# Normalised tokens of a decoder layer: transposes on TensorE, or turned tokens from the host with the root mean square applied behind the products

## The edit

The host passes the tokens a second time, turned, so that the model width lies on the partitions (`x_turned`, `meta_turned`, `rows_turned`), and the norm weights as columns (`g_turned`). VectorE multiplies the turned tiles by the norm weights, ScalarE and VectorE split them from SBUF, and TensorE no longer transposes tokens. The untransposed tokens are still loaded, in a ring of three buffers, for the sums of squares. The inverse root is applied behind the products: for queries, values and gates as the scale of the copy out of PSUM; for keys it is needed along the columns, so ten single transposes (`turn_rows`) bring it into PSUM as a row on all partitions; VectorE copies that row to `rstd_row`, multiplies the rope tables by it, and multiplies each keys b bank by it in PSUM (`scale_b`). The order of loads and of the queues in unit 0 changes with it, and the load of the residual rows moves from unit 3 to the end of the units.

```diff
@@ -59,8 +59,8 @@
 RAW, RING = 3, 4
 GATE_RAW = RAW + 2
 EARLY = 4
-LOADS_BEHIND = {1: (0, 1), 3: (2,), 5: (3,)}
-SPLITS_BEHIND = {0: (0, 1), 2: (2,), 3: (3,)}
+LOADS_BEHIND = {0: (0,), 1: (1,), 2: (2,), 4: (3,)}
+SPLITS_BEHIND = {1: (1,), 2: (2,), 3: (3,)}
...
@@ -156,7 +156,8 @@
 FIRST_PRODUCTS = [P_V, P_V + 1, P_V + 2, P_KA, P_KB, P_V + 3, P_KA + 1, P_KB + 1, P_V + 4, P_KA + 2, P_KB + 2, P_V + 5, P_Q, *range(P_V + 6, PRODUCTS)]
 TOKENS_FOR = {P_KA: 3, P_KB: 3, P_KA + 1: 6, P_KB + 1: 6, P_KA + 2: 8, P_KB + 2: 8, P_Q: KEY_TILES} | {P_V + t: t for t in range(KEY_TILES)}
-TURN_BEHIND = {P_V: 2, P_V + 1: 3, P_V + 2: 4, P_KA: 5, P_KB: 6, P_V + 3: 7, P_KB + 1: 8, P_V + 4: 9}
+ROWS_BEHIND = {P_V + 2: 0, P_KA + 1: 1, P_KA + 2: 2}
+ROW_TILES = ((0, 4), (4, 7), (7, KEY_TILES))
 ORDER = [(0, p) for p in FIRST_PRODUCTS] + [(u, p) for u in range(1, UNITS) for p in range(PRODUCTS)]
 ORDER += [(UNITS, g) for g in range(GATE_PRODUCTS)]
 PRODUCT_NO = {k: n for n, k in enumerate(ORDER)}
...
@@ -376,7 +392,16 @@
         def load_x(n):
             t = norm_tiles[n]
             src = a["x_rows"] if t == "q" else a["meta_tokens"] if t == "meta" else a["x"][t * P:(t + 1) * P, :]
-            sp.dma_start(x_bufs[n][0:norm_place(t)[1], :], src).then_inc(x_loaded[n], 16)
+            if n >= 3:
+                sp.wait_ge(squared, n - 2)
+            sp.dma_start(x_bufs[n % 3][0:norm_place(t)[1], :], src).then_inc(x_loaded[n % 3], 16)
+
+        def load_turned(n):
+            t = norm_tiles[n]
+            src = a["rows_turned"] if t == "q" else a["meta_turned"] if t == "meta" else a["x_turned"][t]
+            if n >= 6:
+                sp.wait_ge(n_lo_done, 2 * (n - 5) + 2)
+            sp.dma_start(turned_tokens(n), blocks(src) if n else src.rearrange("p (k c) -> p k c", k=KT)).then_inc(xt_loaded[n], 16)
         def load_w(n):
             if n >= N_SLOTS:
...
-        for n in range(1, len(norm_tiles)):
-            if n >= 7 and n < 9:
-                sp.wait_ge(n_turned, 2 * (n - 6) + 2)
-            if n > 1:
-                load_x(n)
+        sp.dma_start(g_turned[:, :], a["g_turned"]).then_inc(g_loaded, 16)
+        for n in range(len(norm_tiles)):
+            load_turned(n)
             for slot in LOADS_BEHIND.get(n, ()):
                 load_w(slot)
-            if n == 6:
+            if n:
+                load_x(n - 1)
+            if n == 5:
                 sp.dma_start(cos[:, :], a["cos_k"]).then_inc(tables, 16)
                 sp.dma_start(sin[:, :], a["sin_k"]).then_inc(tables, 16)
+        load_x(len(norm_tiles) - 1)
         sp.dma_start(o_gain[:, :], a["subln_g"]).then_inc(tables, 16)
         sp.dma_start(cos_q[:, :], a["cos_q"]).then_inc(q_tables, 16)
         sp.dma_start(sin_q[:, :], a["sin_q"]).then_inc(q_tables, 16)
         for n, name in enumerate(("lambda_q1", "lambda_k1", "lambda_q2", "lambda_k2")):
             sp.dma_start(lam_in[:, n, :], a[name].broadcast_to([P, HD])).then_inc(lam_loaded, 16)
-        sp.wait_ge(n_turned, 2)
...
@@ -448,6 +468,8 @@
         for n in EARLY_ROWS[0]:
             load_row_slot(n)
         load_w(FIRST_GATE + 4)
+        sp.wait_ge(kb_scaled, 3 * UNITS)
+        sp.dma_start(rstd_row[:, 0:D], a["x_rows"]).then_inc(rows.x_loaded, 16)
         sp.wait_ge(scored, 3 * len(HEADS) * UNITS)
         load_row_slot(1)
         for n in EARLY_ROWS[1]:
...
@@ -459,18 +481,16 @@
     @block.tensor
     def _(pe):
-        def turn_tokens(n):
-
-            m = norm_place(norm_tiles[n])[1]
-            pe.wait_ge(scaled, n + 1)
-            for half in range(2):
-                if n >= 2:
-                    pe.wait_ge(n_lo_done, 2 * (n - 2) + half + 1)
-                for x in range(4):
-                    kt = half * 4 + x
-                    mm = pe.transpose(ps[:, N_BANKS[n % 2][half], x * P:x * P + m],
-                                      x_bufs[n][0:m, kt * P:(kt + 1) * P], ident[0:m, 0:m])
-                mm.then_inc(n_turned, 1)
+        def turn_rows(g):
+
+            first, end = ROW_TILES[g]
+            pe.wait_ge(rooted, end)
+            if g == 2:
+                pe.wait_ge(row_scaled, 1)
+            for n in range(first, end):
+                m, c = norm_place(norm_tiles[n])[1], key_col(n) - key_col(first)
+                mm = pe.transpose(ps[:, ROW_BANKS[g], c:c + m], rstd_of(n, m).broadcast_to([m, P]), ident[0:m, 0:m])
+            mm.then_inc(row_turned, 1)
         def wait_bank(u, p):
...
@@ -658,18 +675,16 @@
     def _(act):
         def square(n):
             m = norm_place(norm_tiles[n])[1]
-            act.wait_ge(x_loaded[n], 16)
+            act.wait_ge(x_loaded[n % 3], 16 * (n // 3 + 1))
             if n:
                 act.wait_ge(squared, n)
-            act.activation(junk[0:m, :], x_bufs[n][0:m, :], ACT.Square, accum_out=n_ssum[0:m, n:n + 1]).then_inc(squared, 1)
+            act.activation(ps[0:m, SQUARE_BANKS, :].rearrange("p b c -> p (b c)"), x_bufs[n % 3][0:m, :], ACT.Square,
+                           accum_out=n_ssum[0:m, n:n + 1]).then_inc(squared, 1)
         def tokens_high(n):
-            m = norm_place(norm_tiles[n])[1]
             for half in range(2):
-                act.wait_ge(n_turned, 2 * n + half + 1)
-                act.activation(normed(n, 0, half),
-                               ps[:, N_BANKS[n % 2][half], :].rearrange("p (k c) -> p k c", c=P)[:, :, 0:m],
-                               ACT.Copy).then_inc(n_hi_done, 1)
+                act.wait_ge(gained, 2 * n + half + 1)
+                act.activation(normed(n, 0, half), turned_tokens(n)[:, half * 4:half * 4 + 4, :], ACT.Copy).then_inc(n_hi_done, 1)
         def split(n):
             if n >= N_SLOTS:
...
@@ -686,15 +701,16 @@
             if u > 1:
                 act.wait_ge(o_squared, u - 1)
             both = ps[:, product_no(u, P_Q) % 3, 0:2 * P].rearrange("p (b h c) -> p b h c", b=2, c=HD)
-            act.activation(q_raw, both[:, 0], ACT.Copy)
-            act.activation(q_twice[:, 2:4, :, :], both[:, 1].unsqueeze(2).broadcast_to([P, 2, 2, HD]), ACT.Copy).then_inc(q_copied, 1)
+            act.wait_ge(rooted, len(norm_tiles))
+            act.activation(q_raw, both[:, 0], ACT.Copy, scale=rstd_of(KEY_TILES))
+            act.activation(q_twice[:, 2:4, :, :], both[:, 1].unsqueeze(2).broadcast_to([P, 2, 2, HD]), ACT.Copy, scale=rstd_of(KEY_TILES)).then_inc(q_copied, 1)
         def open_gates(g):
             act.wait_ge(gate_done, g + 1)
             act.wait_ge(ka_added, 3 * UNITS)
             dst = rows.gates[g // 2][:, (g % 2) * 4:(g % 2 + 1) * 4, :]
-            act.activation(dst, blocks(ps[:, product_no(UNITS, g) % 3, :]), ACT.Sigmoid).then_inc(gate_copied, 1)
+            act.activation(dst, blocks(ps[:, product_no(UNITS, g) % 3, :]), ACT.Sigmoid, scale=rstd_of(KEY_TILES)).then_inc(gate_copied, 1)
         def copy_keys(u, c):
             j, n = 3 * u + c, K_CHUNKS[c][1]
...
@@ -735,8 +751,9 @@
                 act.wait_ge(valued, 3 * GROUPS * u - GROUPS + 1 + t // TILE_GROUP)
             else:
                 act.wait_ge(zeroed, 3)
+                act.wait_ge(rooted, t + 1)
             act.activation(v[0:m, t, :, 0, :], value_sums(u, t).rearrange("p (b c) -> p b c", c=HD),
-                           ACT.Copy).then_inc(v_hi_done, 1)
+                           ACT.Copy, scale=rstd_of(t, m)).then_inc(v_hi_done, 1)
         def turned_high(u, what, g):
             act.wait_ge(turned, TURN_NO[u, what, g] + 1)
...
@@ -813,14 +830,15 @@
             act.wait_ge(o_summed, u + 1)
             act.activation(o_part[:, 0, :], outs[:, 0, u * P:(u + 1) * P], ACT.Square, accum_out=o_ssum[:, u:u + 1]).then_inc(o_squared, 1)
-        square(0)
-        square(1)
+        split(0)
         for n in range(len(norm_tiles)):
             tokens_high(n)
             for slot in SPLITS_BEHIND.get(n, ()):
                 split(slot)
-            if n + 2 < len(norm_tiles):
...
@@ -960,19 +978,38 @@
     @block.vector
     def _(dve):
-        def scale(n):
+        def gain(n):
             m = norm_place(norm_tiles[n])[1]
-            dve.wait_ge(rooted, n + 1)
-            dve.scalar_tensor_tensor(out=x_bufs[n][0:m, :], in0=x_bufs[n][0:m, :], scalar=n_rstd[0:m, n:n + 1],
-                                     in1=gain[0:m, :], op0=ALU.mult, op1=ALU.mult).then_inc(scaled, 1)
+            dve.wait_ge(xt_loaded[n], 16)
+            for half in range(2):
+                x = turned_tokens(n)[:, half * 4:half * 4 + 4, :]
+                dve.tensor_tensor(x, x, g_turned[:, half * 4:half * 4 + 4].unsqueeze(2).broadcast_to([P, 4, m]), ALU.mult).then_inc(gained, 1)
         def tokens_low(n):
-            m = norm_place(norm_tiles[n])[1]
             for half in range(2):
                 dve.wait_ge(n_hi_done, 2 * n + half + 1)
-                dve.tensor_tensor(normed(n, 1, half),
-                                  ps[:, N_BANKS[n % 2][half], :].rearrange("p (k c) -> p k c", c=P)[:, :, 0:m],
```

(117 more changed lines are left out.)

24 lines of the change are left out of this document (9 added, 15 removed).

## What the kernel has to compute

```python
hn = rmsnorm(h, norm_mix_g[layer])          # h: (1040, 1024)
proj = hn @ w_in[layer]                     # (1024, 8 * 1024)
qa, ka, va, qb, kb, vb, ga, gb = jnp.split(proj, split_idx, axis=-1)
qa, ka = rope(qa), rope(ka)                 # heads of 64
# a: differential attention (softmax, two heads minus lam times each other)
# b: stick-breaking attention (strictly causal, log_sigmoid and a reversed cumsum)
merged = jax.nn.sigmoid(ga) * ua + jax.nn.sigmoid(gb) * ub
h = h + merged @ w_out[layer]
hm = rmsnorm(h, norm_mlp_g[layer])
h = h + jnp.square(jax.nn.relu(hm @ w_up[layer])) @ w_down[layer]
h = rmsnorm(h, norm_final_g)

def rmsnorm(x, g):
    return x * lax.rsqrt(jnp.mean(x * x, axis=-1, keepdims=True) + EPS) * g
```

## Baseline

| | before |
|---|---|
| time, median of 3 runs | 707.39 us (705.89 to 707.60) |
| profiled execution, its slowest core | 705.4 us |
| spans of the 8 cores | 695.2 to 705.4 us |
| TensorE matmul busy | 677.9 us, 96%, 4504 instructions |
| VectorE busy | 507.1 us, 72% |
| ScalarE busy | 393.0 us, 56% |
| GpSimd busy | 102.1 us, 14% |
| DMA | 93.90 MB, 133 GB/s |
| chain of waits | PE 69%, issue 21%, DVE 5%, DMA 2%, ACT 1% |

### One profiled run, no edit

How to read it: one execution, slowest core, us unless ns; L and a number is a source line. 1 busy time by engine, 2 the same in 40 slices (tenths; PEclk the granted TensorE clock), 3 DMA queues, 4 the chain that set the end, 5 groups by cost and what they waited for, 6 DMA issues and landing times.

```text
span 705.4 us, 11412 instructions; the slowest of 8 cores (695.2 to 705.4 us)
## 1 busy us (share of the span) xinstructions
PE 677.9 (96%) x4504; PEld 643.7 (91%) x4504; DVE 507.1 (72%) x709; ACT 393.0 (56%) x601; POOL 102.1 (14%) x104
## 2 busy tenths in 40 slices
PE   4999979999999999999999999999999999999995
PEld 3999879999999999999999999999988887888884
DVE  5877888566756766675676667568688899877773
ACT  5655644554554455455445545544568766766661
POOL 2210140042014004201400420140020100000000
PEclk9999999999999999999999999999998888888887
DMA  8912223015102301510240151023699899999980
GB/s 273 316 44 85 81 71 105 3 32 153 57 2 81 120 11 33 145 34 1 81 123 8 33 144 35 1 81 100 188 320 282 246 268 311 287 297 300 279 263 30
DMA packets 23845, 93.90 MB, mean 133 GB/s; under 512 B 4576, under 2 KB 7648, under 8 KB 18160
## 3 DMA queue, kind: packets, MB, share of 16 engines
q1 hardware_dynamic: 23792, 93.17, 43.7%
HBM read 88.37 MB, written 0.52 MB: 126 GB/s over the span
## 4 chain that ended last, share of the span: by engine, by line
PE 69%; issue 21%; DVE 5%; DMA 2%; ACT 1%; SPq 1%; POOL 0%; POOLq 0%; ACTq 0%
PE banks L546 9%; PE banks L547 9%; PE banks L548 8%; PE banks L526 8%; PE banks L525 8%; PE banks L527 8%; PE banks L604 3%; PE banks L627 2%; PE banks L585 2%; PE banks L586 2%; DVE w_lo L981 1%; DMA w_raw<-in_w_units 1%; PE banks L471 1%; DVE k_stack L999 1%; PE banks L622 1%
## 5 line engine op out<-in xcount | busy, mean ns | idle before, releaser
L546 PE MATMUL banks<-w_lo,hn_hi 128*128 128x256 f32 (+1 forms) x520 | 146.9, 282 | 0.5 <-DVE w_lo L981 0.5
L547 PE MATMUL banks<-w_hi,hn_lo 128*128 128x256 f32 (+1 forms) x520 | 146.3, 281 | 0.0
L548 PE MATMUL banks<-w_hi,hn_hi 128*128 128x256 f32 (+1 forms) x520 | 146.2, 281 | 0.0
L525 PE MATMUL banks<-hn_hi,w_lo 128*128 128x344 f32 (+1 forms) x384 | 124.8, 325 | 0.0
L526 PE MATMUL banks<-hn_lo,w_hi 128*128 128x344 f32 (+1 forms) x384 | 123.3, 321 | 0.0
L527 PE MATMUL banks<-hn_hi,w_hi 128*128 128x344 f32 (+1 forms) x384 | 122.9, 320 | 0.0
L546 PEld LDWEIGHTS banks<-w_lo,hn_hi 128*128 128x128 f32 (+1 forms) x520 | 97.0, 187 | 1.4 <-issue 0.9
L548 PEld LDWEIGHTS banks<-w_hi,hn_hi 128*128 128x128 f32 (+1 forms) x520 | 97.4, 187 | 0.3
L547 PEld LDWEIGHTS banks<-w_hi,hn_lo 128*128 128x128 f32 (+1 forms) x520 | 97.1, 187 | 0.2
L981 DVE TENSOR_TENSOR w_lo<-w_raw,w_hi 128x1024 fp32r<-128x1024 f32 x58 | 73.8, 1276 | 10.4 <-ACT w_hi L680 10.0
L525 PEld LDWEIGHTS banks<-hn_hi,w_lo 128*128 128x128 f32 x384 | 72.2, 188 | 0.0
(11 more groups left out here) (219 smaller groups left out, 1477.9 us busy)
## 6 DMA issues: line engine op xcount, KB each, us to landing
hn_raw<-in_w_rows SPq DMA_DIRECT2D x32, 1024.0 KB, 11.9
w_raw<-in_w_units SPq DMA_DIRECT2D x58, 512.0 KB, 4.4
f_raw<-in_w_rows SPq DMA_DIRECT2D x10, 1024.0 KB, 9.9
att<-in_x SPq DMA_DIRECT2D x6, 512.0 KB, 11.6
rope<-rope SPq DMA_DIRECT2D x64, 43.0 KB, 1.9
first_raw<-in_w_rows SPq DMA_DIRECT2D x2, 1024.0 KB, 6.1
rope<-in_w_units SPq DMA_DIRECT2D x3, 512.0 KB, 6.4
mask<-in_w_units SPq DMA_DIRECT2D x3, 512.0 KB, 5.6
```

The costliest lines, as they stand in the source:

```text
L525: pe.matmul(out, lo(slot, k, P), x_hi, start=(k == 0), stop=False)
L546: pe.matmul(out, x_hi, lo(slot, k % 4, 2 * P), start=(k == 0), stop=False)
L547: pe.matmul(out, x_lo, hi(slot, k % 4, 2 * P), start=False, stop=False)
L548: mm = pe.matmul(out, x_hi, hi(slot, k % 4, 2 * P), start=False, stop=(k == KT - 1))
```

## A guess before measuring

TensorE, busy without a gap, was taken to bound the kernel. Gains of 7.6 and 4 us (11.6), less 4, 1 and 1.5, gave about 5 us off 707.4: predicted 702 us, range 696 to 708.

## Timing with the edit

Slower: a run takes 2.7% more time than it did.

| | before, on the same chip | after |
|---|---|---|
| time, median of 5 runs | 707.60 us (705.89 to 730.74) | 729.37 us (725.61 to 779.79) |
| ratio of the times | | 1.027, 95% interval 1.0234 to 1.0307 |
| profiled execution, span of its slowest core | 705.4 us | 736.9 us |
| TensorE matmul busy | 677.9 us, 4504 instructions | 679.0 us, 4433 |
| VectorE busy | 507.1 us | 522.7 us |

Slower by 2.7%, about 19 us by the ratio, where 5 us less had been forecast. In some executions the cores of one die or of both were granted a lower clock, and the ratios leave these out; the profiled execution of after is one of them (0.81 on all cores from about 70 to 200 us), so lengths behind 70 us are taken from the runs with single edits.

A forecast was written before the change was run, and what follows sets the result against it.

The forecast's parts named there:

- Transposes off TensorE give 7.6 us net: On TensorE's chain: ten token transpose groups of about 0.87 us removed, 8.7 us, less 1.1 us for ten root-row transposes.
- The first product starts 4 us earlier: At the front, first product at 13.19 us: a small gain column and first weight slot suffice, priced at 4 us.
- The row transposes stall TensorE for 4 us and the second weight slot and tiles for 1 us: TensorE's queue, near 20 us: row transposes need tile 3's sum of squares, 4 us; second weight slot and tiles, 1 us.
- VectorE gets about 12 us more work, charged 1.5 us: Three half-microsecond keys b scalings per unit, 12 us in all; room from 200 to 300 us, 1.5 us charged at 90-100 us.
- Slower, 711 us: Late keys b bank release makes TensorE wait about 1 us per unit, plus 8 us front load stall; slower 0.14.

## Afterwards

### Why the prediction was wrong

The main cause of the slowdown is at the front, in unit 0. The tokens are read twice, 4.7 MB more on queues that were already full, so SyncE reaches the first rope swap at 47.2 us instead of 32.0, with 2 MB just issued ahead of it. The swap lands at about 58 us. VectorE stops 13.18 us in its in-order queue at the rope product that needs it, and the low part of the next token tile, behind it in that queue, keeps TensorE idle for 11.4 us. Issuing that one swap ahead of the last bulk loads took the time from 729.37 to 720.49 us; leaving out the second reading, with the swap where it was, gave 718.54 us. Neither reaches the 707 to 710 us of the kernel before: the work on the root row (single transposes on TensorE, and on VectorE the copies, the products with the rope tables and the scaling of keys b) is a second cause beside the reads.

By ratios to the kernel before, times 707 us, the 19 us of loss (1.027) divide as follows, taken out in this order: the late swap 8.8 us (1.027 to 1.0146), the second reading 3.3 us (to 1.0099), all root-row work 9.9 us (to 0.9959), and what is left of the change is a gain of 2.9 us. The intervals of these ratios are 0.0015 to 0.0042 to either side, so a single term is uncertain by some 2 to 4 us. The order matters too. With the second reading taken out first the terms are 10.2 us for it and 1.9 us for the swap's place; only their sum, 12.1 us, stands. With the swap ahead, taking out the root-row work alone gave about 2 us (1.012, one execution) and the second reading alone 3.3 us, but both together 13.2 us: where one is gone, the other holds the stretch from 48 to 70 us, as the waits in the traces suggest. Part of every one of these terms is the clock, which is granted less behind a stop. From 30 to 150 us the shortfall, (1 - granted clock) x length, was 0.2 us before, 4.8 us with only the swap ahead, and 1.2 us with the second reading and the root-row work out too. With the stop in place it was 9.5 us. No run held the clock fixed, so waits and clock are not told apart further.

Step by step:

- **Transposes off TensorE give 7.6 us net.** The 0.87 us of a group was right, the count was not: eight groups stand between the products, 7.0 us, and the other two ran before the first product. Their worth was smaller still. In the kernel with neither the second reading nor the root-row work, TensorE comes to the third keys chunk at 45.6 us, where before had 51.7: 6.1 us, of which 1.9 us were won before the first product. But only 2.2 us of it remain by the end of the units (524.2 against 526.4) and 2.9 us in the time. From the first to the third long GpSimd operation the kernel before took 51.9 us and this one 53.7, with VectorE busy 9.96 of 10 us in both from 90 to 100 us. From the third keys chunk to that third operation 3.7 us are given back: 2.6 us as added idle time of TensorE, which fits a pace set by VectorE but was not tested, and 1.0 us as clock. The forecast took 1.5 us off for that stretch.
- **The first product starts 4 us earlier.** It starts 1.4 to 1.9 us earlier in every changed kernel (11.6 to 12.2 against 13.5 us, means of the cores). The 6.51 us wait for the broadcast gain is gone, and the first weight slot was there early: ScalarE split it at 7.26 us (slowest core). But in VectorE's queue the gain product of the first full turned tile stands ahead of that slot's low part, and VectorE waits 4.43 us for the tile:

```profile
9.26 1.29 DVE L986 TENSOR_TENSOR att<-att,g_turned 128x512 f32<-128x512 f32 x2 [4.43 <-DMA att<-in_x_turned]
```

What was won was lost again by the first keys chunk (26.9 against 25.8). From the first product to there TensorE stood idle 3.9 us in the changed kernel (mean of the cores) and not at all before. The clock took part of it too. Before, transposes ran on TensorE from 9.58 us, and its matmuls followed each other by 0.12 us from 14.3 us on. In the changed kernel TensorE had done nothing before 12.06 us (slowest core), and its matmuls come 0.21 us apart until 20.9 us. Between 14.2 and 20.9 us, less a wait of 1.8 us for the low part of the second weight slot, that is 4.9 us of matmuls that by an estimate from the two spacings would have taken 2.8. The step in the trace of the changed kernel (start us, us, what):

```profile
20.43 0.41 PE L566 MATMUL banks<-w_lo,hn_hi 128*128 128x256 f32 x1
20.64 0.41 PE L567 MATMUL banks<-w_hi,hn_lo 128*128 128x256 f32 x1
...
21.05 0.28 PE L566 MATMUL banks<-w_lo,hn_hi 128*128 128x256 f32 x1
21.17 0.28 PE L567 MATMUL banks<-w_hi,hn_lo 128*128 128x256 f32 x1
```

- **The row transposes stall TensorE for 4 us and the second weight slot and tiles for 1 us, since the tokens come twice.** This is the step that failed. The extra 4.7 MB, 13 us of transfers, were seen and were priced at one place, the sum of squares of token tile 3. The stall before the first row transposes was 1.8 us in the changed kernel (mean of the cores, 0 to 2.8), 0.6 us with only the swap ahead, and 3.1 us with the tokens read once as well, so the second reading is not its only source. The same bytes push back whatever the queue issues behind them, and that list held the partition swap, a small transfer that SyncE issues at its place in program order. Behind those bytes it cost 8.8 us by the ratios (1.027 to 1.0146). The forecast asked which load the new work waits for; it had to ask what stands behind the new loads.
- **VectorE gets about 12 us more work, charged 1.5 us.** The size was right: 522.7 against 507.1 us busy, 15.6 more, with the gain at 685 ns for half a tile and the keys b scaling at 522 ns. The place was wrong. From 200 to 300 us the work is free, as forecast, and leaving out the 21 scalings of units 1 to 7 gave 2 to 3 us in all. But in unit 0 root-row copies, table products and keys b scalings sit in the chain ScalarE, VectorE, TensorE: with the reads single and the swap ahead, ScalarE still waited up to 5.4 us for a scaled bank and TensorE 3.6 us for a late weight split. Taking the root-row work out in all units was worth 9.9 us. Of it the three scalings of unit 0 are 1.7 us and those of units 1 to 7 some 2 to 3 (taken out of other kernels, and each no larger than its uncertainty). The rest, 5 to 6 us, is by difference the row transposes, the copies and the table products. No run divided these, but the traces place much of it at TensorE's wait for the inverse root: with the row work the first keys chunk starts at 28.5 us, without it at 24.6 us.
- **Slower, 711 us, if every unit releases the keys b bank about 1 us later and the front loses 8 us.** The front half of that rival came out, larger, and for another reason. The per-unit half did not: consecutive units are 61.71 us apart before and 61.72 to 61.74 in most units with the swap ahead, 62.3 at most.

Two candidates of the traces fell on the chip. That SyncE's waits for the ring of three token buffers delay the swap: with these loads issued by GpSimd the time stayed at 729.77 us (ratio 1.0276), with the swaps issued at 49.2 us. That the loss is made by the keys b scalings of the later units: without them 726.47 us.

The stop is longer than the wait for the swap by the order of the queue. The Trainium skill states in "TensorE: Matmul & The Clock Gate", section "Architectural detail: the array is 16× 32×32, not 1× 128×128", that the queues of ScalarE and VectorE are strict FIFO. The trace agrees: the subtraction for tile 8 needs nothing of the swap and had its input from ScalarE at 45.1 us, when VectorE had just stopped (44.90 us), yet it starts only behind the rope products and the root row, at 61.3 us.

### What to carry to other kernels

Before adding bytes to a full DMA queue, list every transfer that the same engine issues behind them and find the smallest one on which a compute engine stands: here 8.8 us hung on four swaps of 44 KB, and moving their issue ahead of the last bulk loads gave them back. In a front stage where loads, VectorE and TensorE are all nearly full, a cause taken out alone can show little; take out pairs before calling one harmless. And price work taken off TensorE by the next stage in which another engine sets the pace: 6.1 us won at 50 us were 2.2 us at 525 us.

### What the runs showed of the hardware

- A small transfer issued behind bulk loads takes their time: the swap's four pieces of 44 KB, issued at 47.2 us right behind three weight slots of 512 KB, landed 7.9 us after issue in the median. Issued at 35.9 us, ahead of the last bulk loads but among the token tiles, they took 6.7 us; in the kernel before, from 60 to 200 us, with the DMA share at 0.24, transfers of the same size took 1.9 us. So moving the swap made it land earlier more than faster.
- An idle stretch costs TensorE more than its length: with the stop of about 11 us the granted clock was 0.54 from 60 to 70 us, near the lower of its two levels (1.2 of 2.4 GHz), and the third keys chunk, from its first matmul to that of the next chunk, took 5.7 to 6.9 us on the eight cores where it takes 3.8 to 4.1 us at the full clock.
- At the start of the kernel TensorE ran at twice the time per matmul until 20.9 us where it had nothing to do before its first product, and until 14.2 us where transposes had run from 9.58 us. So the transposes, which look like pure cost, seem to have been raising the clock; no run here varied that alone.
- One execution of the changed kernel was granted 0.81 on all eight cores for some 130 us, with TensorE busy nearly throughout, while in the other profiled executions the shortfall between 70 and 150 us, (1 - granted clock) x length, was 0.2 to 3.7 us (means of the cores).
